# Gate products woven into attention, ScalarE tables loaded by hand, and expert weights in a ring of 7 and 8 matrices

**Profiler page.** One profiled execution on the slowest core, in us unless ns is written; L12 is line 12 of the kernel. 1 busy time (PEld: TensorE's weight loads), 2 busy tenths in 40 slices (PEclk: granted clock), 3 DMA queues, 4 the chain that ended last, 5 costly groups with the idle time before them and its releaser, 6 DMA issues.

```text
span 1908.8 us, 23929 instructions
## 1 busy us (share of the span) xinstructions
PE 1559.7 (82%) x9857; PEld 907.1 (48%) x9857; DVE 723.2 (38%) x1356; ACT 331.6 (17%) x674; POOL 176.5 (9%) x170
## 2 busy tenths in 40 slices
PE   3999898778999985999999629896868984987781
PEld 1335558634444333655656315544844433544441
DVE  2434675863444144000010054477684424100002
ACT  2244211351000010100010023620042010000001
POOL 1003200230000001000000010310021000000000
PEclk8999999879999986999999859997989995989986
DMA  9641224300330796999999531232131427999993
GB/s 341 260 175 40 83 62 149 89 1 0 110 109 26 272 355 257 343 379 398 378 381 392 184 134 45 73 94 85 49 89 67 132 77 292 377 402 392 385 399 138
DMA packets 117666, 382.39 MB, mean 200 GB/s; under 512 B 37839, under 2 KB 42087, under 8 KB 102711
## 3 DMA queue, kind: packets, MB, share of 16 engines
q1 hardware_dynamic: 101318, 343.92, 48.7%
q0 software_dynamic: 7440, 24.88, 4.1%
q10 hardware_dynamic: 8800, 12.07, 1.7%
HBM read 355.59 MB, written 25.23 MB: 200 GB/s over the span
## 4 chain that ended last, share of the span: by engine, by line
PE 61%; DMA 15%; DVE 13%; ACT 4%; SPq 4%; issue 3%; POOL 0%; ACTq 0%; DVEq 0%; POOLq 0%
PE bank L1152 13%; PE bank L1251 10%; DMA RING<-in_w_up 8%; PE bank L878 6%; PE bank L965 6%; PE bank L1175 4%; PE bank L1260 4%; PE bank L1272 3%; PE bank L817 2%; SPq L524 2%; PE bank L902 2%; PE bank L1298 2%; DMA RING<-in_w_down 1%; PE bank L1083 1%; DVE RING L1901 1%
## 5 line engine op out<-in xcount | busy, mean ns | idle before, releaser
L1251 PE MATMUL bank<-RING,WORK 128*64 128x256 f32 x2176 | 268.8, 404 | 49.0 <-DMA RING<-in_w_up 35.7
L1251 PEld LDWEIGHTS bank<-RING,WORK 128*64 128x64 f32 x2176 | 170.1, 146 | 147.7 <-issue 88.0
L878 PE MATMUL bank<-HT,RING 128*128 128x512 f32 (+1 forms) x384 | 163.9, 583 | 4.9 <-DVE HT L1737 3.3
L1152 PE MATMUL bank<-RING,HT 128*128 128x512 f32 x384 | 165.7, 593 | 1.7 <-DVE WORK L2108 1.7
L2297 DVE TENSOR_TENSOR WORK<-bank,WORK 128x384 f32<-128x384 f32 (+1 forms) x32 | 15.7, 491 | 333.1 <-PE bank L1272 168.2
L1260 PE MATMUL bank<-RING,WORK 128*64 128x512 f32 x544 | 124.2, 598 | 4.7 <-ACT WORK L1597 2.9
L878 PEld LDWEIGHTS bank<-HT,RING 128*128 128x128 f32 x384 | 75.0, 199 | 88.6 <-issue 83.1
L1152 PEld LDWEIGHTS bank<-RING,HT 128*128 128x128 f32 x384 | 72.8, 190 | 93.1 <-issue 90.9
L817 PE MATMUL bank<-RING,HT 128*128 128x496 f32 (+3 forms) x320 | 114.2, 514 | 3.0 <-DMA RING<-in_w_in 3.0
L817 PEld LDWEIGHTS bank<-RING,HT 128*128 128x128 f32 x320 | 61.6, 194 | 53.0 <-issue 44.8
L1175 PE MATMUL bank<-RING,HT 128*128 128x512 f32 x192 | 84.8, 597 | 1.3 <-DVE HT L2130 1.3
(11 more groups left out here) (335 smaller groups left out, 1865.1 us busy)
## 6 DMA issues: line engine op xcount, KB each, us to landing
RING<-in_w_gate SPq DMA_DIRECT2D x34, 2048.0 KB, 12.2
RING<-in_w_up SPq DMA_DIRECT2D x34, 2048.0 KB, 14.2
RING<-in_w_down SPq DMA_DIRECT2D x34, 2048.0 KB, 12.8
RING<-in_w_mod SPq DMA_DIRECT2D x24, 2048.0 KB, 8.5
RING<-in_w_in SPq DMA_DIRECT2D x18, 2048.0 KB, 8.5
expert_rows<-WORK ACTq DMA_DIRECT2D x68, 128.0 KB, 7.0
RING<-in_w_o SPq DMA_DIRECT2D x4, 2048.0 KB, 7.9
low_rows<-RING SPq DMA_DIRECT2D x16, 256.0 KB, 2.1
```

The lines of the kernel that those rows point to most:

```text
L878: mm = pe.matmul(bank[i % 2][:, n], w[:, k, (c % 4) * P:(c % 4 + 1) * P], HT[:, k, n], start=k == 0, stop=k == KD - 1)
L1152: mm = pe.matmul(bank[n % 8][:, :], lhs[:, k, t * P:(t + 1) * P], w[:, k0 + k, :], start=k == 0, stop=k == nk - 1)
L1251: mm = pe.matmul(bk[64 * q:64 * q + 64, 0:256], xT[:, u, k * c:k * c + 64], w[:, k, 256 * q:256 * q + 256], start=k == 0, stop=k == KD - 1)
```

**Starting point.**

- time, median of 3: 1906.65 us (1906.5 to 1911.39)
- the profiled execution: 1910.75 us, span 1908.8 us
- PE busy: 1559.7 us (82%)
- DVE busy: 723.2 us (38%)
- ACT busy: 331.6 us (17%)
- DMA over the span: 382.39 MB, mean 200 GB/s
- chain that ended last: PE 61%, DMA 15%, DVE 13%, ACT 4%, SPq 4%, issue 3%

**Reference program.**

```python
def merge_branches(ya, yb, gate_a, gate_b, w_oa, w_ob, w_o):
    return (jax.nn.sigmoid(gate_a) * (ya @ w_oa) + jax.nn.sigmoid(gate_b) * (yb @ w_ob)) @ w_o

# mix_tokens: gated DeltaNet and windowed attention on the same input h
qkv_a, z_a, b_a, a_a, q_b, k_b, v_b, gate_a, gate_b = split_in(h @ w_in)
ya, _, _ = mixer_a(qkv_a, b_a, a_a, z_a, ...)        # chunked scan, both directions
yb = window_attn(q, k, heads(v_b, HKV_B), kc, vc, sink)
y = merge_branches(ya, yb, gate_a, gate_b, w_oa, w_ob, w_o)

# moe: two experts per token, out of one group of four
for e in range(N_EXPERTS):                            # 16
    he = jax.nn.silu(t @ w_gate[e]) * (t @ w_up[e])   # 1024 -> 512
    out = out + combine[:, e:e + 1] * (he @ w_down[e])

# reference, per layer
h = modulate(rmsnorm(x, norm1_g[l]), sh1, sc1)
x = x + g1 * y
h = modulate(rmsnorm(x, norm2_g[l]), sh2, sc2)
x = x + g2 * moe(h, w_router, router_bias, w_gate, w_up, w_down)
```

**Modification.** There are three parts. The gate products of the first half of the columns move from the merge into the loop over the attention pairs: half a gate tile (four of its eight `k` steps) is issued behind the scores of each pair, into bank 7, and attention's output uses bank 6 alone. The sigmoid becomes (1 + tanh(x/2))/2: ScalarE computes the tanh, VectorE adds 1 in the instruction that multiplies, and the factor of a half goes into the copy to HT. The early gates are kept in place 3 of the ring. The order of places changes with it, and the first two chunks of layer 1's `w_mod` are loaded ahead of the second chunk of `w_o` instead of after it. Second, the function tables of ScalarE are loaded by hand, one set for logarithm and exponential, one for SiLU, one for exponential and tanh. Third, the expert matrices pass through a ring of 7 places in layer 0 (the six and HT) and of 8 in layer 1 (also 4096 columns of WORK), in the order in which they are used. In layer 1 the first expert's three are requested once the merge's products are done.

```diff
--- before.py
+++ after.py
@@ -45,19 +45,21 @@
...
-    (0, "m0", 1): 3, (0, "m1", 1): 1, (0, "m2", 1): 0, (0, "o", 0): 2, (0, "o", 1): 3,
-    (1, "mod", 0): 0, (1, "mod", 1): 1, (1, "mod", 2): 0, (1, "mod", 3): 1, (1, "mod", 4): 0, (1, "mod", 5): 1,
-    (1, "mod", 6): 0, (1, "mod", 7): 2, (1, "mod", 8): 1, (1, "mod", 9): 0, (1, "mod", 10): 2, (1, "mod", 11): 1,
+    (0, "m0", 1): 1, (0, "m1", 1): 0, (0, "m2", 1): 2, (0, "o", 0): 3, (1, "mod", 0): 0, (1, "mod", 1): 1, (0, "o", 1): 2,
+    (1, "mod", 2): 0, (1, "mod", 3): 1, (1, "mod", 4): 0, (1, "mod", 5): 1,
+    (1, "mod", 6): 0, (1, "mod", 7): 3, (1, "mod", 8): 1, (1, "mod", 9): 0, (1, "mod", 10): 2, (1, "mod", 11): 1,
...
-    (1, "m0", 1): 3, (1, "m1", 1): 1, (1, "m2", 1): 0, (1, "o", 0): 2, (1, "o", 1): 3,
+    (1, "m0", 1): 1, (1, "m1", 1): 0, (1, "m2", 1): 2, (1, "o", 0): 3, (1, "o", 1): 2,
...
-EXPERT_SLOTS = ((3, 4, 5), (0, 1, 2))
+EXPERT_BUFFERS = ((3, "HT", 0, 1, 2, 4, 5), (0, 1, "WORK", 3, "HT", 2, 4, 5))
+BLOCK_BUFFERS = (((6, 0, 1), (2, 3, 4)), ((0, 1, 2), (3, 4, 5)))
 SCALE = DH ** -0.5
+LN_EXP, SILU, EXP_TANH = "natural_log_exp_and_others", "silu_and_others", "exp_and_others"
...
+        early_gates = RING[:, 3, :].rearrange("p (g t n) -> p g t n", g=2, t=NT)
...
-        ga, gb = tk(NT, 512), tk(NT, 512)
+        late_gates = tk(2, NT, 512)
...
+        work_matrix = WORK[:, 12352:16448]
+
+        def matrix(l, b, j):
+
+            place = EXPERT_BUFFERS[l][b]
+            base = {"HT": HT.rearrange("p k n -> p (k n)"), "WORK": work_matrix}[place] if isinstance(place, str) else RING[:, place, :]
+            return base.rearrange("p (k n) -> p k n", n=FE if j < 2 else D)
+
+        def loads_of(l, b):
+
+            n = len(EXPERT_BUFFERS[l])
+            return len(range(b, 3 * NE, n))
...
+                    if plan[n][1] == ("o", 0):
+                        sp.wait_ge(s["mg_d"], c0["mg_d"] + 2 * len(active(l)))
                     load_chunk(n)
...
-                    for n in range(8):
+                    for n in range(2, 8):
                         load_chunk(where[(1, ("mod", n))])
...
                 def expert_part(e, j):
-                    u = e % 2
-                    n = FE if j < 2 else D
+                    m, size = 3 * e + j, len(EXPERT_BUFFERS[l])
                     w = (a["w_gate"], a["w_up"], a["w_down"])[j]
-                    if e >= 2:
-                        name = ("eg_mm", "eu_mm", "ed_mm")[j]
-                        sp.wait_ge(s[name], e - 1)
-                    dst = RING[:, EXPERT_SLOTS[u][j], :].rearrange("p (k n) -> p k n", n=n)
+                    if m >= size:
+                        eu, ju = divmod(m - size, 3)
+                        sp.wait_ge(s[("eg_mm", "eu_mm", "ed_mm")[ju]], eu + 1)
+                    dst = matrix(l, m % size, j)
                     form = "(p k) n -> p k n" if j < 2 else "(k p) n -> p k n"
-                    sp.dma_start(dst, w[l, e, :, :].rearrange(form, p=P)).then_inc(s[f"wl{3 * u + j}"], 16)
-
+                    sp.dma_start(dst, w[l, e, :, :].rearrange(form, p=P)).then_inc(s[f"wl{m % size}"], 16)
+
+                nact = len(active(l))
+                if l:
+                    sp.wait_ge(s["mg_mm"], c0["mg_mm"] + 8 * nact)
+                    sp.wait_ge(s["mT_mm"], c0["mT_mm"] + nact)
+                    for j in range(3):
+                        expert_part(0, j)
                 sp.wait_ge(s["y_mm"], c0["y_mm"] + 2 * len(active(l)))
-                expert_part(0, 0)
                 if l == 0:
+                    sp.wait_ge(S[1]["modmm"], before[1]["modmm"] + 8)
+                if l == 0:
+                    expert_part(0, 0)
+                    expert_part(0, 1)
                     sp.wait_ge(S[1]["modmm"], before[1]["modmm"] + NMOD)
-                for j in range(3):
-                    expert_part(1, j)
+                    expert_part(0, 2)
+                    expert_part(1, 0)
+                    expert_part(1, 1)
+                else:
+                    for j in range(3):
+                        expert_part(1, j)
                 for q in range(2):
                     sp.wait_ge(s[f"h2st{q}"], c0[f"h2st{q}"] + 8 * len(active(l)))
                 sp.wait_ge(s["r_tr"], c0["r_tr"] + len(active(l)))
                 if l == 0:
                     sp.wait_ge(y_zeroed, 16)
-                expert_part(0, 1)
-                expert_part(0, 2)
+                    expert_part(1, 2)
                 for e in range(2, NE):
                     for j in range(3):
                         expert_part(e, j)
...
-                    if m % 2 == 0 and j >= 2:
-                        pe.wait_ge(s["at_y"], c0["at_y"] + j - 1)
+                    if m % 2 == 0 and j:
+                        pe.wait_ge(s["at_y"], c0["at_y"] + j)
                     for q in range(nk):
                         for g in range(GB):
-                            mm = pe.matmul(bank[6 + j % 2][64 * g:64 * g + 64, 256 * (m % 2):256 * (m % 2) + 256],
...
+                def early_gate(n):
+
+                    i, part = (n - 1) // 2, (n - 1) % 2
+                    g, j = divmod(i, len(active(l)))
+                    if part == 0:
+                        if j == 0:
+                            ring_wait(pe, l, (f"m{g}", 0))
+                        if i:
+                            pe.wait_ge(s["mg_a"], c0["mg_a"] + i)
+                    t, w = active(l)[j], ring(l, (f"m{g}", 0))
+                    for k in range(4 * part, 4 * part + 4):
+                        mm = pe.matmul(bank[7][:, :], HT[:, k, t * P:(t + 1) * P], w[:, k, :], start=k == 0, stop=k == KD - 1)
+                    if part:
+                        mm.then_inc(s["mg_mm"], 1)
...
+                    if 1 <= n <= len(pairs):
+                        early_gate(n)
...
+                pe.wait_ge(s["mg_a"], c0["mg_a"] + 2 * len(act_t))
...
-                n = 0
+                n = 2 * len(act_t)
                 for half in range(2):
-                    for step in range(4):
+                    for step in range(0 if half else 2, 4):
...
-                    u = e % 2
-                    pe.wait_ge(s[f"wl{3 * u + j}"], 16 * (e // 2 + 1))
-                    return RING[:, EXPERT_SLOTS[u][j], :].rearrange("p (k n) -> p k n", n=FE if j < 2 else D)
+                    m, size = 3 * e + j, len(EXPERT_BUFFERS[l])
+                    pe.wait_ge(s[f"wl{m % size}"], 16 * (m // size + 1))
+                    return matrix(l, m % size, j)
...
                 for i in range(9):
                     if i < 8:
                         pad(l, i)
+                    if i == 1:
+                        decays(l, s, c0)
+                        act.preload_act_table_set(SILU)
                     if i:
                         silu(l, i - 1)
-                    if i == 1:
-                        decays(l, s, c0)
                     if i == 4:
+                        act.preload_act_table_set(LN_EXP)
                         act.wait_ge(s["gpre_z"], c0["gpre_z"] + 1)
                         act.activation(eg[:, :, :], gcum[:, :, :], ACT.Exp)
                         act.activation(egt[:, :, :], gtot[:, :, :], ACT.Exp)
                         act.activation(ek[:, :, :], ek[:, :, :], ACT.Exp).then_inc(s["gpre_e"], 1)
+                        act.preload_act_table_set(SILU)
                     if i == 5:
                         squares(l, 0)
                     if i == 6:
+                        act.preload_act_table_set(LN_EXP)
                         l2_scale(l, 0)
+                        act.preload_act_table_set(SILU)
                         squares(l, 2)
+                act.preload_act_table_set(LN_EXP)
                 l2_scale(l, 2)
...
+                    if n >= 2 and n % 2 == 0:
+                        i = n // 2 - 1
+                        g, j = divmod(i, len(act_t))
+                        act.wait_ge(s["mg_mm"], c0["mg_mm"] + i + 1)
+                        act.activation(early_gates[:, g, j, :], bank[7][:, :], ACT.Tanh, scale=0.5).then_inc(s["mg_a"], 1)
...
                 nact = len(act_t)
-                for half in range(2):
-                    for step, dst in enumerate((ga, gb)):
-                        for j in range(nact):
-                            n = (4 * half + step) * nact + j
-                            act.wait_ge(s["mg_mm"], c0["mg_mm"] + n + 1)
-                            if half:
-                                act.wait_ge(s["mg_d"], c0["mg_d"] + step * nact + j + 1)
-                            act.activation(dst[:, j, :], bank[n % 8][:, :], ACT.Exp, scale=-1.0).then_inc(s["mg_a"], 1)
-
+                for step in range(2):
+                    for j in range(nact):
+                        n = (4 + step) * nact + j
+                        act.wait_ge(s["mg_mm"], c0["mg_mm"] + n + 1)
+                        act.activation(late_gates[:, step, j, :], bank[n % 8][:, :], ACT.Tanh, scale=0.5).then_inc(s["mg_a"], 1)
+
```

(55 more changed lines are left out.)

**Predicted.** Attention was taken as bound by waits between engines, the merge by TensorE, layer 1's experts by weight loads. Terms 27 + 16 + 7 + 11 + 12 = 73 us gave 1834 us; predicted 1835 us, between 1815 and 1858.

**After the run.** Faster: a run takes 4.4% less time than it did.

The changed kernel takes 1821.07 us (median, 1819.38 to 1825.69) against 1906.58 us of the kernel before. The ratio is 0.9557, with a 95% interval of 0.9524 to 0.959: 85.5 us less.

The account below looks back on a forecast made before the run.

Parts of the forecast that it names:

- Gates into attention: Attention, both layers: moved gate products fill TensorE's idle time, its matmuls run somewhat faster; 27 and 16 us.
- Reciprocals worth nothing: Merge: the reciprocals that go were hidden behind TensorE and give nothing.
- The wait for w_mod: Right behind layer 0's merge: the 7.38 us wait for a w_mod chunk goes by requesting it earlier; 7 us.
- Two more matrices ready in layer 1: Layer 1's experts: two more matrices in place at the start, so two fewer loaded in the bound stretch; 11 us.
- Layer 0's experts gain nothing: Layer 0's experts: bound by TensorE, so no gain.
- ScalarE's table loads: l2_scale, norms and first expert: loads of 1.283 us go, most of them beside other waits; 12 us on the path.
- The slower case: Gates lengthen attention's chain by all 82 us, early loads delay gathers some 15 us each; about 1915 us, slower chance 0.03.

**Why the prediction was right.**

The forecast was 1835 us within 1815 to 1858; the kernel went from 1906.58 to 1821.07 us, so it gained 85.5 us where the sum had 73. The main cause is the place of the gate products, between attention's pairs instead of in the merge: with them back in one block behind attention, and all else as changed, the kernel takes 1882.99 us, 61.9 us more.

- **Gates into attention: forecast 27 and 16 us, measured 37.8 and 19.9** (attention and merge together, layer 0 and layer 1). The step was to move half of the gate products out of the merge, which TensorE alone bounds, into TensorE's idle time in attention. The mechanism was right, the size too small. Two things contribute in layer 0. TensorE's idle time in the stage fell from 31.8 to 10.3 us, which is 21.5 us. The other 16.3 us are work that TensorE does faster: the clock was granted at 0.73 on average in attention and is at 0.98 with the gates between the pairs, and attention's own transposes went from 365 to 273 ns, its output products from 549 to 388 ns. The forecast took 24 us of idle time, read from a stretch that began 14 us into the stage, and only 3 us for faster instructions. That term was the one mis-sized: the 56.18 us of matmuls at a mean clock of 0.72 in the same stretch would take about 40 us at the full clock, an estimate of some 16 us less. In layer 1 the idle time fell from 23.0 to 7.4 us and the clock rose from 0.85 to 0.95. The levels are 1.2 and 2.4 GHz, so a mean of 0.73 says that TensorE was at the lower one for about half the time. The Trainium skill, "TensorE: Matmul & The Clock Gate", section "Part 1: The HAM clock gate", says that the lower level is the default and that activity releases it. The trace agrees: with the gates taken out of attention again the granted clock is 0.70 there, the transposes take 348 ns and the output products 548 ns.
- **Reciprocals worth nothing: right.** The 80.5 us of reciprocals on VectorE ran beside TensorE's products. With tanh in their place but the gates behind attention, attention and merge of layer 0 take 259.2 us, against 259.0 us before.
- **The wait for w_mod: forecast 7 us, measured 2.1.** This step failed. Behind layer 0's merge TensorE waited 7.38 us for a chunk of `w_mod`, and all of it was taken as won. But transposes and a copy of 4.88 us to HT, the operand of the products with `w_o`, had been running beside the wait and ended only 0.5 us ahead of the products with `w_mod`, and they became the next wait. The wait ahead of these products shrank from 7.54 to 7.11 us; the other 1.7 us are the products themselves, 3.62 us at a granted clock of 0.54 before and 1.92 us at 1.00 after. Moving the load ahead was needed all the same: in the new order of places, with `w_mod` behind `w_o`, the gap from the merge to the first product with `w_o` is 22.9 us instead of 9.0.
- **Two more matrices ready in layer 1: forecast 11 us, measured 10.4.** With six places for expert matrices instead of eight and the first loads as early, layer 1's expert stage is 261.25 us long, as in the kernel before (261.4), against 251.0, and the kernel takes 1832.3 us. The gain is the depth of the ring and not the early start: both kernels had filled all their places when the first expert began.
- **Layer 0's experts gain nothing: right.** They took 331.0 us and take 331.8.
- **ScalarE's table loads: forecast 12 us, measured 16 to 19.** With the hand-loaded tables alone, the kernel before went from 1905.9 to 1889.8 us by the medians, 16.1 us, and by 18.6 us in the profiled executions. The mechanism was right, and the estimate that most loads lie beside other waits was too cautious: 25 loads of 1.283 us, 32 us in all, are gone, and half of that or a little more was on the path. About 7 us lay in one stretch of layer 0 where TensorE waited for the normalisation of the keys and queries. Eight loads, 10.3 us, stood on the chain in pairs at four norms, those of both routers, the one ahead of layer 1's projection and the last. The Trainium skill, "ScalarE: Activation LUTs", section "Table sets: the hidden batching unit", states that logarithm followed by exponential needs one load, since a set has both. The trace agrees for the tables loaded by hand, while the automatic loads of the kernel before took one for each of the two.
- **The slower case did not come.** It was that the gates lengthen attention's chain by all of their 82 us and the early loads delay each gather by 15 us. Attention grew by 17.1 and 7.5 us, and the first gathers of the two expert stages took 9.37 and 3.74 us, against 8.43 and 3.72. By the forecast's own terms that case adds up to about 1907 us, not to the 1915 that it gave.

In the total the errors cancel in part: 4.9 us too many on the wait for `w_mod` stand against 14.7 too few on the gates and 4 to 7 on the tables. The parts as read, 57.7 us for the gates, 2.1 for the wait, 10.4 for the ring and 18.6 for the tables, add up to 88.8 us of the 89.0 between the two profiled executions, but so close a fit is luck, since they overlap: of the 18.6 us that the tables gave alone, 1.9 net lay in the two stages of attention and 1.6 in layer 1's experts, which the gates' and the ring's parts count again. Single stages also differ by a few us between kernels that do the same there, so terms below about 3 us are not exact.

**What to carry to other kernels.**

Where one stage is bound by waits between engines and a later one by TensorE alone, independent products of the later one belong between the steps of the first; price it with the idle time and also with what the stage's own matmuls lose to their low granted clock. A wait on the chain is worth what is left when the next dependency behind it is subtracted, so look at what the other engines did during it. Where loads bound a stage, a further buffer that is full when the stage starts can save about one load (two of them saved 10.3 us here), and filling the same buffers earlier saved nothing, as they were full in time either way.

**What the runs showed of the hardware.**

- The same 32 small router products of layer 1 took 3.87 us in the kernel before, at a granted clock of 0.88, and 6.66 us at 0.50 in the kernel before with hand-loaded tables, on the chain both times. Nothing in their stage had changed but ScalarE's table loads. A short stage between waits can differ by 3 us for the clock alone.
- A switch of ScalarE's table between two dependent activations cost 1.32 us from the end of the logarithm to the start of the exponential (135.09 to 136.41 us in the kernel before), hardly more than the 1.283 us of the load itself.
- With the gates between attention's pairs in layer 0 the granted clock stayed at 0.98, though TensorE still idled for 10.3 of 111 us there.
